# Stick-breaking attention on one core: query blocks paired into pieces of 1024 columns, and value differences made in the projection

**Profiler page.** The page is one execution under the profiler, slowest core; times in us unless marked ns, Lnnn a source line. Parts: engine busy times, 40 slices in busy tenths (PEclk is TensorE's granted clock), DMA queues, the critical chain, the costliest instruction groups (busy, mean ns, idle before and its releaser), DMA issues. The chain is left out here.

```text
span 2979.0 us, 57509 instructions
## 1 busy us (share of the span) xinstructions
PE 2703.2 (91%) x23456; PEld 2275.0 (76%) x23456; DVE 1873.3 (63%) x1922; ACT 1238.6 (42%) x1801; POOL 629.2 (21%) x397
## 2 busy tenths in 40 slices
PE   7899999999799999999577768999989999699998
PEld 6687888888587888888476766777778777678887
DVE  4755543435755543434678888889989898743343
ACT  5333333333233333433022226777777777511111
POOL 1522222222522222221454541000000000000000
PEclk9999999999899999999799998999999999899999
DMA  7345543334344543332654424312232220342221
GB/s 305 127 131 161 164 140 99 107 94 151 100 128 143 170 147 106 93 106 82 219 171 141 148 70 143 115 64 95 73 115 81 78 72 30 136 154 85 84 84 43
DMA packets 254234, 354.19 MB, mean 119 GB/s; under 512 B 10656, under 2 KB 191264, under 8 KB 237088
## 3 DMA queue, kind: packets, MB, share of 16 engines
q1 hardware_dynamic: 253504, 350.09, 36.4%
q10 hardware_dynamic: 480, 0.53, 0.1%
HBM read 228.94 MB, written 121.64 MB: 118 GB/s over the span
## 5 line engine op out<-in xcount | busy, mean ns | idle before, releaser
L569 PE MATMUL b_ps<-hc_hi,w 128*128 128x512 f32 x3584 | 930.6, 396 | 37.2 <-DVE u L689 17.2
L569 PEld LDWEIGHTS b_ps<-hc_hi,w 128*128 128x128 f32 x3584 | 667.0, 189 | 177.9 <-issue 24.6
L569 PE MATMUL b_ps<-hc_lo,w 128*128 128x512 f32 x1792 | 485.0, 393 | 0.0
L689 DVE TENSOR_TENSOR u<-b_ps,u 128x512 f32<-128x512 f32 x320 | 220.3, 688 | 387.7 <-PE b_ps L569 387.3
L1441 DVE TENSOR_TENSOR_SCAN run<-akeep,later_row 128x768 f32<-128x768 f32 (+7 forms) x256 | 413.6, 1657 | 72.2 <-ACT akeep L1406 70.9
L569 PEld LDWEIGHTS b_ps<-hc_lo,w 128*128 128x128 f32 x1792 | 339.3, 189 | 73.4
L1395 ACT ACTIVATE wt<-t_ps 128x1024 f32<-128x1024 f32 (+7 forms) x384 | 298.6, 777 | 94.9 <-PE t_ps L1331 92.4
L1406 ACT ACTIVATE akeep<-z_ps 128x1024 f32<-128x1024 f32 (+7 forms) x384 | 298.4, 778 | 84.6 <-PE z_ps L1316 83.0
L1316 PE MATMUL z_ps<-ak,aq 64*128 64x512 f32 (+3 forms) x1920 | 280.5, 391 | 14.0 <-ACTq L1376 11.9
L1347 PE MATMUL o_ps<-wt,ad 128*64 128x128 f32 x4352 | 286.0, 281 | 7.2 <-issue 7.2
L392 POOL TENSOR_TENSOR w_sum<-w_raw 128x512 f32<-128x512 f32 x64 | 86.7, 1355 | 925.8 <-PE b_ps L569 485.6
(11 more groups left out here) (155 smaller groups left out, 3259.7 us busy)
## 6 DMA issues: line engine op xcount, KB each, us to landing
w_raw<-in_w_in SPq DMA_DIRECT2D x64, 1024.0 KB, 6.1
o<-s_o SPq DMA_DIRECT2D x16, 1024.0 KB, 6.6
h_raw<-in_w_ada SPq DMA_DIRECT2D x8, 1024.0 KB, 8.1
xg<-in_x SPq DMA_DIRECT2D x4, 2048.0 KB, 15.8
s_gq<-u SPq DMA_DIRECT2D x32, 256.0 KB, 5.1
s_gf<-u SPq DMA_DIRECT2D x32, 256.0 KB, 3.7
s_gk<-sg SPq DMA_DIRECT2D x32, 256.0 KB, 4.4
s_qhi<-sg SPq DMA_DIRECT2D x32, 256.0 KB, 4.1
```

Source lines behind the costliest of these rows:

```text
L569: mm = nc.tensor.matmul(bank[:, :], wt[:, n % 2, j, k * P:(k + 1) * P], ht[:, j, k * 512:(k + 1) * 512], start=(j < 4 and c == 0), stop=(c ...
L689: nc.vector.tensor_tensor(dst, bank[:, :], add, ALU.add).then_inc(sum_ready, 1)
```

**Timings so far.**

- median of 3 runs: 2981.53 us (2976.65 to 2983.17)
- span of the profiled execution: 2979.0 us
- TensorE matmul busy: 2703.2 us, 91%
- VectorE busy: 1873.3 us, 63%
- ScalarE busy: 1238.6 us, 42%
- GpSimd busy: 629.2 us, 21%
- VectorE scans that open a query block, x256: 413.6 us, mean 1657 ns
- VectorE scans that continue one, x128: 242.6 us, mean 1932 ns
- ScalarE evictions of the transposes, x384: 298.6 us, mean 777 ns
- ScalarE sigmoids, x384: 298.4 us, mean 778 ns
- GpSimd value differences, x8: 41.0 us, mean 5128 ns

**Task.**

```python
def stick_breaking_attention(q, k, v):
    for nb in range(seq // QBLOCK):                      # 16 blocks of 128 queries
        z = einsum('bhtd,bhsd->bhts', qh[t0:t1], kh[:t1]) * scale
        mask = arange(t1)[None, :] < (t0 + arange(QBLOCK))[:, None]
        log_keep = where(mask, log_sigmoid(-z), 0.0)
        rc = cumsum(log_keep, axis=3, reverse=True)      # over keys, from the last
        after = concatenate([rc[..., 1:], 0])
        w = where(mask, exp(log_sigmoid(z) + after), 0.0)
        outs.append(einsum('bhts,bhsd->bhtd', w, vh[:t1]))
```

**Patch.** Query blocks 14 and 0, 13 and 1, ... 8 and 6 share pieces, and 7 and 15 stand alone, so each of 17 pieces a pair of heads has 1024 columns. One scan runs over a piece; where a new query block begins inside it, the second operand (a row of zeros with the triangle of ones, taken with max) sets R back to 1. The two buffers of R are now one piece long each. The evictions by groups of four query blocks follow the new order, and the sums of squares are put in order ahead of the output.

The value differences are made by VectorE in the projection, before the transposes, for the 8 value chunks (4 tiles of 512 tokens each), and the scratch holds differences. The sweep loads them directly, and GpSimd has no work in it. Queries are loaded for all 2048 tokens at once.

```diff
-    for qb in range(TB):
-        end = (qb + 1) * P
-        cut = 0 if end <= D else (512 if end <= D + 512 else D)
-        pieces.append((qb, cut, end - cut))
-        if cut:
-            pieces.append((qb, 0, cut))
+    for big, small in ((14, 0), (13, 1), (12, 2), (11, 3), (10, 4), (9, 5), (8, 6), (7, None), (15, None)):
+        rest = big + 1 - NB
+        pieces.append(((0, big, rest, NB),))
+        if small is not None:
+            pieces.append(((0, small, 0, small + 1), (small + 1, big, 0, rest)))
+        elif rest:
+            pieces.append(((0, big, 0, NB),))
...
-        run = m.sb("run", [P, 2, 2, SEQ])
+        run = m.sb("run", [P, 2, 2, D])
...
-                def difference(i, b, first):
...
-                    nc.gpsimd.tensor_tensor(delta[:, b], val[:, :, :], prev[:, :, :], ALU.subtract).then_inc(delta_ready, 1)
...
# scores: one matmul set for each part of a piece that lies in one 512-column bank
+                    for m0, qb, k0, nb in segs:
+                        for a, z in ((m0, min(m0 + nb, 4)), (max(m0, 4), m0 + nb)):
+                            if a < z:
+                                parts.append((a, qb, k0 + a - m0, z - a))
...
# VectorE in the sweep
+                            if n >= 2:
+                                dve.wait_ge(t_ready, i * (2 * PP) + (2 * (n - 2) + e + 1))
+                            if n >= 1 and (continues(n) or continues(n - 1)):
                                 dve.wait_ge(run_ready, i * (2 * PP) + (2 * (n - 1) + e + 1))
...
+                            nc.vector.tensor_tensor_scan(run[:, e, n % 2, :][:, ::-1], keepf[:, e, n % 2, :][:, ::-1],
+                                                         later[:, lo:lo + D][:, ::-1], start, ALU.mult, ALU.max).then_inc(run_ready, 1)
...
# VectorE in the projection; PE's turn(n, q) of a value chunk waits for dif_ready
+                def differ(n, q):
...
+                    nc.vector.tensor_tensor(dst[:, 1:512], u[:, 1:512], u[:, 0:511], ALU.subtract).then_inc(dif_ready, 1)
...
                     summed(n, 0)
+                    if late:
+                        differ(n - 1, VALUE_ORDER[2])
...
                     summed(n, 1)
+                    if late:
+                        differ(n - 1, VALUE_ORDER[3])
...
                     shape(n, 3)
+                    if is_value(n):
+                        differ(n, VALUE_ORDER[0])
+                        differ(n, VALUE_ORDER[1])
...
# ahead of the output: one operation on the sums of squares becomes eight
-                nc.vector.tensor_scalar(rv[:, 0, n_g:n_all], stats[:, n_g:n_all], 1.0 / SD, EPS, ALU.mult, ALU.add).then_inc(root_in, 1)
+                for g, c, nc_, t in ((0, 0, 2, 0), (0, 2, 2, 13), (1, 0, 2, 2), (1, 2, 2, 11), (2, 0, 2, 4), (2, 2, 2, 9), (3, 0, 3, 6), (3, 3, 1, 15)):
+                    ins = nc.vector.tensor_scalar(by_t[:, :, t:t + nc_, :], swept[:, :, g, c:c + nc_, :], 1.0 / SD, EPS, ALU.mult, ALU.add)
+                ins.then_inc(root_in, 1)
```

**Estimate beforehand.** The prediction took VectorE and TensorE as both near their limit in the sweep. Eight pairs of heads gaining about 8 us each, 64 us, less perhaps 3 us of costs, gave 2920 us, 8 in 10 between 2896 and 2952.

**Outcome.** The edit saved 3.8% of the run time.

The changed kernel takes 2867.07 us (median of 4 runs, 2862.81 to 2868.95) against 2982.35 us before: a ratio of 0.9617, 95% interval 0.9601 to 0.9633.

A forecast was written before the change was run, and what follows sets the result against it.

The forecast's parts named there:

- GpSimd's difference stretches the scans: In the sweep, VectorE scans run slower beside GpSimd's value subtraction; removing it gives back about 4.4 us a pair of heads.
- The undisturbed stretch as the measure of equal pieces: Sweep before, 2240.86 to 2275.90: 4.83 us per 1024 columns of two heads, so seventeen pieces take 82 us a pair.
- The corrections on it: Added to 82 us a pair: about 2 for missing eviction groups, some 3 for TensorE's fewer columns; 87 to 88 expected.
- Uneven pieces: In the sweep, the rest of about 8 us a pair: fewer fixed costs on VectorE and ScalarE, no short-long alternation leaving engines waiting.
- The rival, lockstep of equal pieces with a hand-over at each step: Sweep: single transposing bank and VectorE in lockstep, 5.8 us a piece, about 98.6 a pair, 3003 us; slower given 0.06.
- The costs put against it: Perhaps 3 us: 32 difference groups on VectorE in the projection, a longer first piece, eight small operations ahead of the output.

**Why the direction was right and the size was wrong.**

The main cause is the new cut: with 17 full pieces of 1024 columns a pair of heads, instead of 24 of 128 to 1024, no step pairs a short piece's work on one engine with a long piece's work on another, and TensorE and VectorE both run without gaps. With the changed kernel cut again at the old widths, 24 uneven pieces, and nothing else undone, the time was 2956.98 us instead of 2867.07 us, 89.9 us more, with VectorE's waits before its scans at 87.8 us instead of 11.7 us. The value differences are the smaller part: moved to the projection alone they gave 26.8 us (2954.5 against 2981.25 us), and put back on GpSimd in the changed kernel they cost 21.8 us. The two parts, 89.9 and 26.8 us, add up to 116.7 us, close to the 115.3 us measured for both.

- **GpSimd's difference stretches the scans: right, somewhat oversized.** The forecast put it at about 4.4 us a pair of heads, 35 us in all, from one stalled group of scans. All scans lost 29.8 us of busy time with the differences moved alone, and the time fell by 26.8 us, 3.4 us a pair. "SBUF — State Buffer" of the Trainium skill, in "Who interferes with whom", says that a VectorE instruction with two inputs in SBUF contends with a GpSimd instruction that reads SBUF. The trace agrees: with the subtraction put back on GpSimd in the changed kernel, two scans of 4.45 us took 8.78 us beside a GpSimd operation of 4.71 us.
- **The undisturbed stretch as the measure of equal pieces: close, with some luck.** The forecast read 4.83 us for 1024 columns of two heads, 82 us a pair of heads, from a stretch of long pieces in the kernel before (2240.86 to 2275.90 us). Measured are 645.9/136 = 4.75 us, and 80.7 us a pair. Two things in the stretch nearly cancel: it held 1.35 us of VectorE waiting (0.60 + 0.75 us), 3.2 us on a whole pair, that equal pieces don't have, and it lacked evictions worth 2 us a pair.
- **The corrections on it: this is the step that failed.** The forecast added 2 us a pair because the stretch had too few eviction groups, and 3 us because TensorE handled about 5% fewer columns there than VectorE, hence 87 to 88 us. The first is real work, but the 3.2 us of waits in the same stretch were not taken off, nor the fixed cost of its narrower pieces. The second holds only if TensorE was full in the stretch, as its matmul records, 33.90 of 35.04 us busy, make it look. It wasn't: it did 538 matmuls there, 15.4 a us, and does 16.8 a us with equal pieces (1348 in 80.10 us), both at a granted clock of 1.00 (2.4 GHz). At that rate the 573 matmuls that go with the stretch's columns would have fitted into 34.1 us (an estimate from these windows and the 1344 matmuls of a whole pair, evictions included). TensorE does limit the equal pieces, as 0.24 us more of its work a piece, 33 us, made the kernel 34 us slower; but at about 4.7 us a piece, not at the 5.0 us that 82 + 3 us a pair comes to. These 6 to 7 us a pair, over 8 pairs, are the missing 53 us.
- **What pointed to it.** "Perfetto Trace Analysis" of the Trainium skill, in "Identifying the Most-Contended Engine", says that the busy share of matmuls is "not a good measure of how close you are to roofline", and names the busy share of the weight loads, beside MFU (the matmul work done against the peak), in its place. The trace agrees: weight loads were busy 83% (29.03 of 35.04 us) in the stretch that the forecast took for full, and 91% (73.00 of 80.10 us) in the sweep after.
- **Uneven pieces: right in kind, far too small.** This is the same miss from the other side. Of the 8 us a pair that the forecast expected to gain, 4.4 were GpSimd's, which left 3.6 us for the uneven pieces; they were worth 89.9/8 = 11.2 us. The forecast named the alternation of short and long but gave its waits no price of their own; VectorE's waits before its scans sum to 83.5 us before, and they didn't go with the GpSimd stalls (86.3 us with the differences moved alone).
- **The rival, lockstep of equal pieces with a hand-over at each step, 5.8 us a piece: wrong.** A piece took 4.75 us. TensorE's timeline goes from the transposes of one piece to the scores and the products of others with no idle time noted between them.
- **The costs put against it: small, but twice what was said.** The forecast gave 3 us, and 5.9 us came. The projection ends 2.7 us later, the sweep starts another 1.9 us later, and the output part is 1.3 us longer.

Open is how the cut's 90 us divides between evenness and count. 26 nearly equal pieces took 2924.89 us, 32 us less than 24 uneven ones and 58 us more than 17; but that cut also makes more and narrower score matmuls, on a TensorE whose records read 99.7% busy.

**What to carry to other kernels.**

In a pipeline over several engines with lags of two or three steps, try to cut the work so that every step is the same size: with unequal steps, an engine that is done early with a short piece waits while the others work on the long piece still in flight. Before you call an engine full from its busy share, compare how much work it gets through in a us with a stretch where it runs without gaps; here the matmul records read 97% busy at 15.4 matmuls a us, and 16.8 were possible. Where two engines are both near full, ask by a small added dose on each which one is the limit.

**What the hardware showed that I had not expected.**

Nearly the same mix of matmuls read 63.0 ns of busy time each in a stretch of the kernel before (33.90 us for 538) and 59.4 ns in the kernel after (80.10 us for 1348), where the bursts follow each other without gaps, at a granted clock of 1.00 in both. A stretch whose matmul records cover 97% still had room.

A scan beside a GpSimd subtraction doesn't slow down in part, it stands nearly still: two scans of 4.45 us grew by 4.33 us beside 4.71 us of GpSimd. And a small VectorE operation between two scans cost less than its record: 268 ns recorded on average, 190 ns from its start to the next scan's.
